# Two queues for x, C work ahead of the first conv and of the samples' norm, samples' state work on GpSimd

**Profile.** One profiled execution on the slowest core, in us unless ns is written; L12 is line 12 of the kernel. 1 busy time (PEld: TensorE's weight loads), 2 busy tenths in 40 slices (PEclk: granted clock), 3 DMA queues, 4 the chain that ended last, 5 costly groups with the idle time before them and its releaser, 6 DMA issues.

```text
span 1553.2 us, 25547 instructions; the slowest of 8 cores (1540.0 to 1553.2 us)
## 1 busy us (share of the span) xinstructions
PE 1478.5 (95%) x8696; PEld 840.4 (54%) x8770; DVE 761.5 (49%) x1318; ACT 571.9 (37%) x1135; POOL 443.9 (29%) x661
## 2 busy tenths in 40 slices
PE   4799999999899999999999999999998999999996
PEld 1354444445665666666565544444566566666654
DVE  4464433432876444372368444343187644433267
ACT  2355543002253653211235544300225365321045
POOL 1514351112612551111441625111161255111110
PEclk9899999999999999999999999999999999999998
DMA  8727554455536548435466455445553754553643
GB/s 174 132 60 173 78 92 70 88 80 88 103 57 98 78 69 150 70 57 94 72 104 115 72 83 90 73 85 80 89 104 64 93 78 68 87 84 81 124 109 111
DMA packets 116636, 142.74 MB, mean 92 GB/s; under 512 B 50496, under 2 KB 59616, under 8 KB 116448
## 3 DMA queue, kind: packets, MB, share of 16 engines
q0 software_dynamic: 59408, 106.08, 45.0%
q1 hardware_dynamic: 57104, 35.04, 8.3%
HBM read 232.13 MB, written 16.95 MB: 160 GB/s over the span
## 4 chain that ended last, share of the span: by engine, by line
PE 86%; DVE 5%; DMA 4%; issue 3%; ACT 1%; SPq 0%; DVEq 0%; POOL 0%; ACTq 0%; POOLq 0%
PE pb L471 49%; PE pb L696 28%; PE pb L484 5%; DMA R<-gd 2%; PE pb L509 1%; DMA WS<-w_in 1%; PE pb L554 1%; PE pb L569 1%; DMA H<-xt 1%; DVE H L929 1%; DVE RS L1089 1%; DVE RS L1090 0%; DVE R L1074 0%; DVE R L1100 0%; SPq L1377 0%
## 5 line engine op out<-in xcount | busy, mean ns | idle before, releaser
L471 PE MATMUL pb<-N,WS 128*128 128x384 bf16 (+2 forms) x3588 | 632.2, 337 | 14.6 <-DVE R L1100 7.2
L471 PEld LDWEIGHTS pb<-N,WS 128*128 128x128 bf16 x3616 | 354.6, 98 | 284.5 <-issue 20.1
L696 PE MATMUL pb<-R,WS 128*128 128x512 bf16 (+2 forms) x2540 | 457.7, 337 | 1.1
L696 PEld LDWEIGHTS pb<-R,WS 128*128 128x128 bf16 x2560 | 250.1, 98 | 196.9 <-issue 1.0
L1180 DVE TENSOR_SCALAR pb<-pb 128x512 f32<-128x512 f32 (+2 forms) x320 | 189.4, 596 | 257.5 <-PE pb L471 238.6
L781 ACT ACTIVATE SQ<-H 128x512 bf16<-128x512 f32 (+2 forms) x256 | 139.5, 547 | 446.7 <-DVE H L1187 390.5
L881 ACT ACTIVATE R<-pb 128x512 bf16<-128x512 f32 (+2 forms) x320 | 162.1, 514 | 211.6 <-DVE pb L1180 211.2
L471 PE MATMUL pb<-R,WS 128*128 128x512 bf16 (+2 forms) x1005 | 190.3, 339 | 4.1 <-ACT R L841 3.1
L1186 DVE TENSOR_TENSOR pb<-pb,RS 128x512 f32<-128x512 f32 (+2 forms) x80 | 47.6, 596 | 287.6 <-PE pb L696 287.4
L1255 POOL DMA_DIRECT2D WS<-w_down x128 | 67.7, 532 | 383.9 <-PE pb L696 285.9
L471 PEld LDWEIGHTS pb<-R,WS 128*128 128x128 bf16 x1016 | 99.6, 98 | 83.1 <-issue 6.6
(11 more groups left out here) (142 smaller groups left out, 1101.6 us busy)
## 6 DMA issues: line engine op xcount, KB each, us to landing
WS<-w_up POOLq DMA_DIRECT2D x128, 256.0 KB, 4.2
WS<-w_down POOLq DMA_DIRECT2D x128, 256.0 KB, 4.4
WS<-w_in POOLq DMA_DIRECT2D x59, 256.0 KB, 5.2
WS<-w_out POOLq DMA_DIRECT2D x32, 256.0 KB, 5.3
WS<-w_pg POOLq DMA_DIRECT2D x32, 256.0 KB, 4.4
H<-xt SPq DMA_DIRECT2D x16, 256.0 KB, 10.7
yt<-H SPq DMA_DIRECT2D x2, 2048.0 KB, 11.3
gd<-R SPq DMA_DIRECT2D x12, 256.0 KB, 2.9
```

The source lines that it names most:

```text
L471: ins = nc.tensor.matmul(pb[:, 0:cols], self.slot(i)[:, k0 + k, :], rhs(k), start=(at == 0), stop=(at == len(order) - 1))
L696: ins = nc.tensor.matmul(pb[:, 0:t.w], self.slot(i)[:, k, :], self.HID[:, kq * 8 + k, t.lo:t.lo + t.w], start=(kq == 0 and k == 0), stop=( ...
```

**Starting point.**

| | us |
|---|---|
| median of 3 runs | 1558.1 (1556.71 to 1670.47) |
| profiled execution, its own time | 1554.25 |
| its span (slowest core) | 1553.2 |
| TensorE busy | 1478.5 |
| VectorE busy | 761.5 |
| ScalarE busy | 571.9 |
| GpSimd busy | 443.9 |

**Reference program.**

```python
n = rms_norm(h, g_mix)
a_v, a_g, u_b, c_b, c_c, c_x = split(n @ w_in)        # 384, 384, 256, 384, 384, 384 columns
glu = a_v * sigmoid(a_g)
out_a = silu(layer_norm(causal_depthwise_conv([st_a, glu], conv_a_w) + conv_a_b))
out_b = einsum(multiscale_pool([st_p, u_b]) - u_b, pool_w) * pool_scale   # means over 2, 4, 8, 16 rows
out_c = c_b * causal_depthwise_conv([st_c, c_c * c_x], conv_c_w)           # width 3
h = h + concat(out_a, out_b, out_c) @ w_out
h = h + square(relu(rms_norm(h, g_mlp) @ w_up)) @ w_down
h = h + sigmoid(rms_norm(h, g_ple) @ w_ple_gate) * (p[i] @ w_ple_proj)
```

**Change tried.** The first tile of x is loaded by the queues of two engines (even chunks SyncE, odd chunks ScalarE), weights are asked for when its first chunk has landed, and the second tile's load waits no longer for the first. In pass 0 squares have twelve buffers of their own, the second tile's gated projection comes ahead of its pooling projection, the first C pair (`cc`, `cx`) and its short conv go ahead of the conv, and the diagonal matrices are built in parts among the gated products. In the passes with samples, the samples' root of the norm comes after the copies of `cc`, and the samples' conv, pooling and short conv go from VectorE to GpSimd. The last norm's scaling of the first tile goes to GpSimd too. Core of the diff, parts cut:

```diff
-    def squares(t):
-        return [("sq", "nx", c, t) for c in range(8)]
+    def sq(t, *cs):
+        return [("sq", "nx", c, t) for c in cs]
+
+    def sums(t, *cs):
+        return [("sum", "nx", c, t) for c in cs]
 
     def rest(t):
-        return [("sum", "nx", c, t) for c in range(8)] + [("norm", "nx", 0, t)] + [("nm", "nx", c, t) for c in range(8)]
-
-    out = [s for c in range(8) for s in (("sq", "nx", c, t_a), ("sum", "nx", c, t_a))] + rest(t_a)[8:]
-    out += [("u", "", i, t_a) for i in range(2)] + [("a", "", 0, t_a)] + squares(t_b)[:NSQ] + [("a", "", j, t_a) for j in (1, 2)]
-    out += [s for c in range(8) for s in ([("sq", "nx", c, t_b)] if c >= NSQ else []) + [("sum", "nx", c, t_b)]] + rest(t_b)[8:]
-    return out + [("u", "", i, t_b) for i in range(2)] + [("a", "", j, t_b) for j in range(3)]
+        return [("norm", "nx", 0, t)] + [("nm", "nx", c, t) for c in range(8)]
+
+    out = [s for c in range(8) for s in sq(t_a, c) + sums(t_a, c)] + rest(t_a)
+    out += [("u", "", i, t_a) for i in range(2)] + [("a", "", 0, t_a)] + sq(t_b, 0, 1) + [("a", "", 1, t_a)] + sq(t_b, 2, 3, 4)
+    out += [("a", "", 2, t_a)] + sq(t_b, 5, 6, 7) + sums(t_b, *range(8)) + rest(t_b)
+    return out + [("a", "", j, t_b) for j in range(3)] + [("u", "", i, t_b) for i in range(2)]
...
         if n == 0:
-            out[4:4] = [("c", 0, t) for t in tiles]
+            out[0:0] = [("c", 0, t) for t in tiles]
             out += [("ln", 0, None), ("silu", 0, None)]
         else:
-            out += [("c", 0, tiles[0]), ("ln", 0, None)] + [("c", 0, t) for t in tiles[1:]] + [("silu", 0, None)]
+            out += [("c", 0, tiles[0]), ("ln", 0, None)] + [("c", 0, t) for t in tiles[1:]]
+            out += ([("ln_s", 0, None)] if seg else []) + [("silu", 0, None)]
...
+        def fresh_rows(t):
+
+            def rows(k):
+                pe.wait_ge("n", "nx", -1, k, t.idx)
+                return self.N[:, k, t.lo:t.lo + t.w]
...
+                if n == 0 and m == 0 and t is SEG_TILES[0][1]:
+                    side_by_side([ag, av], fresh_rows(t), t.w, range(8), "all")
+                    return
...
+            for t in tiles if n == 0 else []:
+                cc(0, t)
+                cx(0, t)
             for g in range(6):
-                if n == 0 and g == 4:
-                    for t in tiles:
-                        cc(0, t)
-                        cx(0, t)
                 conv(n, g)
                 if g >= 2:
...
+        t = SEG_TILES[0][0]
+        nc.scalar.dma_start(out=self.PRM[:], in_=self.prm).then_inc(*M.dma("prm_in"))
+        for c in range(1, 8, 2):
+            nc.scalar.dma_start(out=self.H[:, c, t.h0:t.h0 + t.w], in_=self.xt[:, c, t.h0:t.h0 + t.w]).then_inc(*M.dma("x_in%d_t0" % c))
...
+        def build_diag(l, j, half=None):
+
+            q, nq = (j * 8, 8) if half is None else (j * 8 + 4 * half, 4)
+            ins = nc.vector.tensor_tensor(self.DG[:, q:q + nq, :, :].rearrange("p q d (r c) -> p (q d r) c", c=16),
+                                          self.MSK[:].unsqueeze(1).broadcast_to([128, nq * 40, 16]),
+                                          self.WT[:, q * 40:(q + nq) * 40].unsqueeze(2).broadcast_to([128, nq * 40, 16]), op=ALU.mult)
+            if half != 0:
+                ins.then_inc(*M.inc("diag", l, j))
...
-        def states(n, l, j):
-
-            dve.wait_ge("glu", n, j, SEG_TILES[1][-1].idx)
-            chained(nc.vector.tensor_scalar(self.STA[:, j, :], self.STA[:, j, :], 0.5, None, op0=ALU.mult))
-            chained(nc.vector.scalar_tensor_tensor(self.YAS[:, j, :], self.STA[:, j, 32:48], self.CAWT[:, j, 30:31],
-                                                   self.YAH[:, j, :], op0=ALU.mult, op1=ALU.add))
-            nc.vector.tensor_scalar(self.YAS[:, j, :], self.YAS[:, j, :], self.col(P_CAB + l * 3 + j), None, op0=ALU.add
-                                    ).then_inc(*M.inc("ya_s", n, j))
-            dve.wait_ge("ya_s", n, j)
-            nc.vector.tensor_tensor(self.YSS[:, j, :], self.YAS[:, j, :], self.YAS[:, j, :], op=ALU.mult
-                                    ).then_inc(*M.inc("ys_s", n, j))
...
+            if n == 0:
+                for t in tiles:
+                    gated_x(n, 0, t)
+                conv_c_rows(n, l, seg, 0)
...
-                if seg == 1 and g == 4:
-                    states(n, l, 2)
-                if n == 0 and g in (1, 3):
-                    window_means(n, seg, 1 if g == 1 else 0)
+                if n == 0 and g == 3:
+                    window_means(n, seg, 1)
             if seg == 0:
                 dve.wait_ge("gc", n)
-            gated_x(n, 0, tiles[0])
+            if n > 0:
+                gated_x(n, 0, tiles[0])
             variance(n)
             for j in range(3):
                 centred(n, j)
             if seg == 1:
                 samples_centred(n)
-            for t in tiles[1:]:
-                gated_x(n, 0, t)
+            if n > 0:
+                for t in tiles[1:]:
...
+        def states(n, l, j):
+
+            ya = self.YAS[:, j, :]
+            pool.wait_ge("glu", n, j, SEG_TILES[1][-1].idx)
+            chained(nc.gpsimd.tensor_scalar(self.STA[:, j, :], self.STA[:, j, :], 0.5, None, op0=ALU.mult))
+            chained(nc.gpsimd.tensor_scalar(ya, self.STA[:, j, 32:48], self.CAWT[:, j, 30:31], None, op0=ALU.mult))
+            chained(nc.gpsimd.tensor_tensor(ya, ya, self.YAH[:, j, :], op=ALU.add))
+            nc.gpsimd.tensor_scalar(ya, ya, self.col(P_CAB + l * 3 + j), None, op0=ALU.add).then_inc(*M.inc("ya_s", n, j))
+            pool.wait_ge("ya_s", n, j)
+            nc.gpsimd.tensor_tensor(self.YSS[:, j, :], ya, ya, op=ALU.mult).then_inc(*M.inc("ys_s", n, j))
+            pool.wait_ge("ys_s", n, j)
+
+        def pool_samples(n):
+            for i in range(2):
+                mean = self.SMT[:, 0, :]
+                pool.wait_ge("us", n, i, SEG_TILES[1][-1].idx)
+                chained(nc.gpsimd.tensor_tensor(mean, self.SSS[:, i, :], self.STU[:, i, 16:32], op=ALU.add))
+                chained(nc.gpsimd.tensor_scalar(mean, mean, self.INVW[:, i:i + 1], None, op0=ALU.mult))
+                nc.gpsimd.tensor_tensor(self.MIX[:, 3 + i, 1024:1040], mean, self.STU[:, i, 16:32], op=ALU.subtract
+                                        ).then_inc(*M.inc("pls", n, i))
+                pool.wait_ge("pls", n, i)
+
+        def conv_samples(n, l, j):
+
+            w0, w1, w2 = (self.col(P_CCW + l * 9 + k * 3 + j) for k in range(3))
+            a, b = self.RS[:, 1024:1040], self.SMT[:, 1, :]
+            pool.wait_ge("v", n, j, SEG_TILES[1][-1].idx)
+            if j:
+                pool.wait_ge("mix_c", n, j - 1, SEG_TILES[1][-1].idx)
+            chained(nc.gpsimd.tensor_scalar(a, self.STV[:, j, 2:18], w2, None, op0=ALU.mult))
+            for v, w in ((self.SCC[:, j, :, 1], w1), (self.SCC[:, j, :, 0], w0)):
+                chained(nc.gpsimd.tensor_scalar(b, v, w, None, op0=ALU.mult))
+                ins = nc.gpsimd.tensor_tensor(a, a, b, op=ALU.add)
+                if w is w1:
+                    chained(ins)
+            ins.then_inc(*M.inc("conv_s", n, j))
+            pool.wait_ge("conv_s", n, j)
...
-        load(0)
-        load(1)
-        pool.wait_ge("x_in7", 0)
-        for i in range(2, NSLOT):
+        pool.wait_ge("x_in0_t0")
+        for i in range(NSLOT):
             load(i)
         nc.gpsimd.dma_start(out=self.PW[:], in_=self.pw).then_inc(*M.dma("pw_in"))
-        pool.wait_ge("x_in_t1")
+        pool.wait_ge("x_in3_t1")
...
+                    if PASSES[conv][1] == 1:
+                        pool.wait_ge("tw", conv, 0)
+                        for j in range(3):
+                            states(conv, PASSES[conv][0], j)
+                        pool_samples(conv)
                     add_conv(conv)
+                for j in range(3 * PASSES[conv][1]):
+                    if i == self.worder.index(("w_in", conv, 8 + j)) + NSLOT:
+                        if j == 0:
+                            pool.wait_ge("st_in", conv)
+                        conv_samples(conv, PASSES[conv][0], j)
             load(i)
             for squares in added.get(i, []):
                 add_squares(*squares)
+        for what, kind, m, t in STEPS[LAST] + TAIL[LAST]:
+            if what == "fo" and kind == "fin" and t.li == 0:
+                pool.wait_ge("rs", kind, LAST, t.idx)
+                h = self.H[:, m, t.h0:t.h0 + t.w]
+                chained(nc.gpsimd.tensor_tensor(h, h, self.root(kind, LAST, t), op=ALU.mult))
+                nc.gpsimd.tensor_scalar(h, h, self.gain(kind, LAST, m), None, op0=ALU.mult
+                                        ).then_inc(*M.inc("fo_pool", kind, LAST, m, t.idx))
...
-            for c in range(8):
+            for c in range(0, 8, 1 if t.idx else 2):
...
-        nc.sync.dma_start(out=self.PRM[:], in_=self.prm).then_inc(*M.dma("prm_in"))
+        load_x(SEG_TILES[0][0])
```

(122 more changed lines are left out.)

**Predicted.** The prediction took TensorE as the limit, busy 1478.5 us of 1553.2, so only some 75 us idle could be won. Terms of 9, 2, 2 and 2 us made 15 off 1558.1: 1543, range 1529 to 1557.

**Effect.** New time over old: 0.9954, so close to no change.

The changed kernel takes 1552.75 us (median of 7 runs, the lowest 1547.92); the kernel before, run again beside it, takes 1558.32. The ratio is 0.9954 (95% interval 0.9934 to 0.9973): faster by 0.46%, some 7 us.

A forecast was written before the change was run, and what follows sets the result against it.

The forecast's parts named there:

- The start: Start of pass 0: earlier transfers, the pooling projection behind the gated one and the C pair, partly overlapping, taken as 9 us.
- The transfers: Start of pass 0: two queues and weights asked for earlier bring the loads forward by about 3 us.
- with the C pair it fills the conv's wait: Pass 0: moving the pooling projection behind the gated one, with the C pair, fills the conv's wait of 3.7 us.
- The late short conv: Late in pass 0: the first short conv leaves VectorE's queue, where TensorE waited 2.4 us for its products; 2 us.
- The passes with samples: Two waits up to 3.6 us follow VectorE's tiny operations; moving these to GpSimd gives perhaps 1 us a pass, 2 us.
- moving the work shortens a queue: Passes with samples: taking the tiny operations to GpSimd shortens VectorE's queue by perhaps 1 us a pass.
- The prediction's strongest way to the other side: GpSimd's weight loads held behind state work, early x taking bandwidth: start's 9 lost, 3 more per sample pass; 1560 us.
- The end: Behind the last matmul: the first tile's eight output scalings go to GpSimd, shortening VectorE's queue; 2 us.

**Why the direction was right and the gain was half of the forecast.**

The prediction was 15 us off 1558: 9 from the start of pass 0, 2 from the first short conv's leaving VectorE's late queue, 2 from the passes with samples and 2 from the end. Measured were 7 us (ratio 0.9954, 0.9934 to 0.9973). The direction and the time's range held; the size did not.

The main cause: the change did bring TensorE to the first conv 4.4 us earlier with 6.85 us of extra work done, but in clearing the old waits it made new ones: 6.3 us in pass 0 for the first LayerNorm sums, and in the passes with samples a wait for GpSimd's sum of the conv rows (10.5 us on the slowest core; on cores where it is shorter the shuffle through memory is late instead, and the two together make 3.8 to 6.7 us a pass on every core). With the short conv's rows put back behind LayerNorm, which removes the first, the ratio goes to 0.9877; with the samples' state work four weight loads earlier, which shortens the second, to 0.9872; and with both and the old shuffle order to 0.9787. A third wait, for the shuffle in pass 2, made that pass 4.5 us longer in the profiled execution, and its cause is open.

- The start, 9 us forecast. The transfers were under-sized: with the old loads put back the first conv comes 5.3 us later, where the sum had 3. The 3.7 us that the prediction takes for the conv's wait in pass 0 is the longest of the whole run and stands in pass 1; pass 0 has two, of 1.57 and 2.26 us, whose sum of 3.8 is close to it by luck. The step that failed is "with the C pair it fills the conv's wait". It counted the C pair on TensorE alone. The pair's VectorE part, the short conv's rows, also went ahead of the conv, in the queue in which the conv's own results stand. The rows' three steps took 6.2 us there instead of the usual 3.3, beside GpSimd's window sums, and TensorE stood for 6.3 us. With only those rows behind LayerNorm again, the stretch from the first conv matmul to the first `w_out` matmul of pass 0 takes 42.6 us in the median instead of 52.4.
- The late short conv, 2 us forecast. The wait of 2.4 us within the first `w_out` matmuls fell to 1.0, and from the first of them to the first conv matmul of pass 1 it took 291.1 us instead of 293.8. But the wait ahead of the pooling map grew to 3.7 us from 1.9. By these numbers about 1 us of the 2 is left; no run tests it alone.
- The passes with samples, 2 us forecast. The waits for VectorE's products did go, 7.2 us. The step that failed is that moving the work shortens a queue: it was counted as gone from VectorE and at nothing on GpSimd. GpSimd's 21 small operations took 9.9 us in front of the sum of the conv rows, for which TensorE then waited 6.2 and 4.3 us on the slowest core. From the first conv to the first `w_out` matmul pass 1 became 1.7 us shorter and pass 3 1.0 us longer. With the work back on VectorE the ratio is 0.9942 (0.9922 to 0.9962), not to be told from 0.9954; with it on GpSimd but earlier in the queue, passes 1 and 3 get 3.4 and 4.9 us shorter. That edit also takes four weight loads out of the shuffle's way, and the shuffle's wait in these passes went too; the shares are not shown. The prediction's strongest way to the other side named GpSimd's order, but with the weight loads as the victim; what came late was the sum.
- The end, 2 us forecast. From the first `w_out` matmul of pass 3 to TensorE's last matmul it took 316.3 us in the median instead of 318.9, so this term was of the right size. It was won ahead of the last matmul and not behind it: from there VectorE works on for 5.9 us in both kernels, and its last 15 scalings take 7.0 us in both. No run tests this term alone.
- Not forecast: pass 2, which has no samples, takes 66.0 instead of 61.5 us in the changed kernel's profiled execution. The third part of the shuffle lands late there on six of the eight cores. The change also swapped two transfers of the shuffle, but four other kernels with that order show 61.7 to 63.7 us, so why it lands late stays open. The change further has ScalarE load its function tables ahead of their use at some places; no term of the forecast has it and no run tests it.

**What to carry to other kernels.**

When work is moved ahead of a wait, follow it on every engine that it uses: the filler's part on VectorE stood in front of the very results that the wait was for. When small operations move to an idle engine, look at what that engine already owes the critical path and put them behind the moment when their inputs are ready, not at the next convenient place in its queue. Here waits on separate stretches added up, so each is worth its own test: three edits that leave all the work in place took the gain from 0.46% to 2.1%.

**What the runs showed of the hardware.**

In the changed kernel three VectorE steps on 128x1024 of on-chip memory (the short conv's rows in pass 0, 66.2 to 72.6 us) took 1.58, 2.72 and 1.86 us while GpSimd ran its window sums, and 0.75, 1.28 and 1.28 us elsewhere in the same execution. GpSimd's timeline at that time:
```profile
67.40 2.16 POOL L1332 TENSOR_TENSOR R<-R 64x1024 f32<-64x1024 f32 x1
69.60 1.93 POOL L1333 COPY R<-R 64x1024 f32<-64x1024 f32 x1
```
These take 1.89 and 1.03 us elsewhere, so both engines were held up. The times fit turns: VectorE's second step began at 67.92 us and ended at 70.64, some 1.1 us behind the end of the first of these; GpSimd's copy, begun at 69.60, ended 0.9 us behind that step. No run tests this further. VectorE operations of 128x512 that read the matmul's result took 0.69 us whether GpSimd ran or not. The Trainium skill, "SBUF — State Buffer", section "Who interferes with whom", says that a VectorE instruction with two inputs in SBUF contends with a GpSimd instruction that reads SBUF, and so do `tensor_scalar` forms in the two-port modes; the trace agrees.

Small operations cost on GpSimd by their number here: in the changed kernel the samples' states and pooling took 9.9 us for 21 operations on 16 or 48 columns, and in the kernel before 4.7 us for 16 on VectorE (an estimate from its timeline: three times 1.16 us, and 1.2 us). The Trainium skill, "GPSIMD Engine Reference", section "Engine selection", has one-input operations near VectorE's rate and two-input ones about twice as slow; the trace shows neither at this size: a one-input operation on 16 columns took 0.33 us on GpSimd against 0.23 on VectorE, a two-input one mostly 0.22 against 0.18, and each hand-over to the next on GpSimd some 0.15 to 0.23 us more.

That wait of TensorE in pass 0 cost more than its length: in the ten microseconds around the end of its 6.3 us the granted clock was 0.66, and the eight matmuls behind it took 2.04 us instead of the 1.11 that they took at a clock of 1.00.
